# One quarter of the embedding's products placed in the first norm, with its weights loaded and split twice

### Which function is being tuned?

```python
qkv = x @ w_qkv + b_qkv                                  # 16 heads of 64, 2 key/value heads
...                                                      # sliding window of 128, learned sinks, ALiBi
x = layer_norm(ALPHA * x + attention @ w_o, ln1_g, ln1_b)
ple = (p @ ple_w) * sigmoid(x @ ple_gate_w + ple_gate_b) # p: 2048 x 256, ple_w: 256 x 1024
g, u = split(causal_depthwise_conv(x @ w_up, conv_w, conv_b))
ffn = (gelu(g) * u) @ w_down                             # inner width 2816
x = layer_norm(ALPHA * x + ffn + ple, ln2_g, ln2_b)
```

### What was edited?

Block 1 of half 0 (six products of 512 columns, a quarter of the embedding) leaves the attention's tail. A new unit `r`, the same weights as `p0`, comes between `p1` and `g0`; it is loaded and split a second time, its low part by GpSimd. The six products run in two groups of three, before and after the turn of the first normalised block, in place of a dummy product. The PSUM banks of the embedding and of the turned blocks are dealt anew, ScalarE copies the moved quarter out during the gates, and its high copy of `g2` and GpSimd's low part of `g2` move from before the norm to the gates.

```diff
--- before.py
+++ after.py
@@ -43,7 +43,7 @@
 LATE = 4
 BEHIND = 2
 ORDER = ([("k", 0), ("q", 0), ("v", 0)] + [("q", j) for j in range(1, PAIRS)] + [("p", 0)]
-         + [("o", n) for n in range(KT)] + [("p", 1)] + [("g", k) for k in range(KT)] + [("ug", 0), ("uu", 0)]
+         + [("o", n) for n in range(KT)] + [("p", 1), ("r", 0)] + [("g", k) for k in range(KT)] + [("ug", 0), ("uu", 0)]
          + [("ug", 1), ("uu", 1)]
          + [u for f in range(BEHIND, NF - LATE + BEHIND) for u in (("ug", f), ("uu", f), ("d", f - BEHIND))]
          + [u for f in range(NF - LATE + BEHIND, NF) for u in (("ug", f), ("uu", f))] + [("d", f) for f in range(NF - LATE, NF)])
@@ -53,7 +53,7 @@
 FIRST_ROW = 3328 // 4
 RAW = 6
 SPLIT = 6
-WARM_START, WARM_LN1 = 10, 1
+WARM_START = 10
 ACTS = LATE
 SUMS_FROM = 6
 RESIDUAL = [(half, b, part) for half in range(2) for b in range(2) for part in range(3)]
@@ -94,7 +94,7 @@
 
 def build(nc, first_in, pT_in, w_q, w_o, w_ple, w_gate, w_up, w_down, columns, tables, halo_tables, sinks,
           ln1_g, ln1_b, gate_b, ln2_g, ln2_b, out):
-    weights = {"q": lambda i: w_q[i - 1], "p": lambda i: w_ple[i], "o": lambda i: w_o[i], "g": lambda i: w_gate[i], "ug": lambda i: w_up[2 * i],
+    weights = {"q": lambda i: w_q[i - 1], "p": lambda i: w_ple[i], "r": lambda i: w_ple[0], "o": lambda i: w_o[i], "g": lambda i: w_gate[i], "ug": lambda i: w_up[2 * i],
                "uu": lambda i: w_up[2 * i + 1], "d": lambda i: w_down[i]}
 
     with ExitStack() as ctx:
@@ -227,7 +227,7 @@
         B_Q, B_S, B_PV, B_V, B_VT = (0, 1), ((2, 3), (4, 5)), (6, 7), 6, 7
         B_K = 4
         B_H, B_HS = 0, (0, 1)
-        B_O, B_X1, B_PLE, B_HALO = (0, 1), (1, 2), ((1, 7), (2, 3)), 3
+        B_O, B_X1, B_PLE, B_HALO = (0, 1), (2, 1), ((1, 3), (2, 1)), 3
 
         def rows_bank(b, half):
 
@@ -257,6 +257,10 @@
         def used(kind, i):
 
             return w_used, UNIT[kind, i] + 1
+
+        def ple_unit(i, b):
+
+            return UNIT["r", 0] if (i, b) == (0, 1) else UNIT["p", i]
 
         def low_done(u):
 
@@ -421,8 +425,6 @@
                 pe.wait_ge(v_ok, 1)
                 if j >= 2:
                     pe.wait_ge(o_lo, j - 1)
-                if j == PAIRS - 1:
-                    pe.wait_ge(ple_ok, 1)
                 for b in range(TB):
                     pe.wait_ge(probT_ok[b], j + 1)
                 for t, first, end in ((1, 0, TOK), (0, 0, P), (2, P, TOK)):
@@ -481,16 +483,12 @@
 
             def embed(i, b, k, terms=(0, 1, 2)):
 
-                u = UNIT["p", i]
-                if (b, k) == (0, 0) and 0 in terms:
+                u = ple_unit(i, b)
+                if k == 0 and 0 in terms and (i, b) != (1, 1):
                     pe.wait_ge(*low_done(u))
+                if (i, b, k) == (0, 0, 0):
                     pe.wait_ge(p_lo, 1)
-                    if i == 0:
-                        pe.wait_ge(h_read, 1)
-                if (i, b, k) == (0, 1, 0):
-                    pe.wait_ge(o_lo, PAIRS - 2)
-                if i == 1 and k == 0:
-                    pe.wait_ge(ple_ok, 2)
+                    pe.wait_ge(h_read, 1)
                 w = split[u % SPLIT]
                 for n in terms:
                     e, m = ((0, 0), (0, 1), (1, 0))[n]
@@ -498,7 +496,7 @@
                                      w[m][:, k * HALF:(k + 1) * HALF], start=(k, n) == (0, 0), stop=(k, n) == (1, 2),
                                      skip_group_check=True)
                 if k == 1:
-                    last.then_inc(w_used if b == TB - 1 else ple_ps, 1)
+                    last.then_inc(ple_ps if (i, b) == (1, 0) else w_used, 1)
 
             def keep_warm(n):
 
@@ -511,7 +509,7 @@
                     pe.wait_ge(h_lo, 1)
                     pe.wait_ge(o_lo, PAIRS - 2)
                 if n == 1:
-                    pe.wait_ge(ple_ok, TB)
+                    pe.wait_ge(ple_ok, 1)
                 if n >= 2:
                     pe.wait_ge(z_ok, n - 1)
                 stationary(UNIT["o", n], bank[B_O[n % 2]][:, 0:NQ], tokens(os_, 0, NQ), o_lo,
@@ -533,8 +531,8 @@
 
             def turn_x1(k):
 
-                if k == 1:
-                    pe.wait_ge(ple_ok, 2 * TB - 1)
+                if k <= 1:
+                    pe.wait_ge(ple_ok, 2 + k)
                 if k >= 2:
                     pe.wait_ge(x1_lo, k - 1)
                 if k in ZN_FIRST:
@@ -658,11 +656,10 @@
             scores(PAIRS - 1)
             for k in range(2):
                 embed(0, 0, k)
-            embed(0, 1, 0)
             turn_prob(PAIRS - 2)
-            embed(0, 1, 1)
+            turn_prob_block(PAIRS - 1, 0)
             halo_weigh_v()
-            turn_prob(PAIRS - 1)
+            turn_prob_block(PAIRS - 1, 1)
             halo_turn_o()
             turn_rden(PAIRS // 2 - 1)
             for i in (PAIRS - 2, PAIRS - 1):
@@ -679,9 +676,9 @@
             embed(1, 0, 1)
             for k in range(2):
                 embed(1, 1, k)
-            keep_warm(WARM_LN1)
-
+            embed(0, 1, 0)
             turn_x1(0)
+            embed(0, 1, 1)
             for k in range(KT):
                 gates(k)
                 if k + 2 < KT:
@@ -766,10 +763,10 @@
                 copy(oh[:, j, HALO:NQ], bank[B_PV[j % 2]][:, 0:TOK]).then_inc(o_hi, 1)
 
             def ple_out(i, b):
-                if b == 0:
-                    sc.wait_ge(ple_ps, i + 1)
+                if (i, b) == (1, 0):
+                    sc.wait_ge(ple_ps, 1)
                 else:
-                    sc.wait_ge(*used("p", i))
+                    sc.wait_ge(w_used, ple_unit(i, b) + 1)
                 copy(ple[:, b, i * HALF:(i + 1) * HALF], bank[B_PLE[i][b]][:, :]).then_inc(ple_ok, 1)
 
 
@@ -827,7 +824,6 @@
             exp_sink(PAIRS // 2 - 1)
             prob_out(PAIRS - 2)
             prob_out(PAIRS - 1)
-            ple_out(0, 1)
             sc.wait_ge(h_oT, 1)
             copy(oh[:, :, 0:HALO], bank[B_H][:, 0:HR].rearrange("p (t j) -> p j t", t=HALO)).then_inc(h_hi, 1)
             rden_out(PAIRS // 2 - 1)
@@ -838,7 +834,8 @@
             for n in range(2, KT):
                 high("o", n)
             high("p", 1)
-            for k in range(3):
+            high("r", 0)
+            for k in range(2):
                 high("g", k)
             ple_out(1, 0)
 
@@ -863,6 +860,9 @@
                 if k == 0:
                     normalise_z(2)
                     ple_out(1, 1)
+                if k == 1:
+                    ple_out(0, 1)
+                    high("g", 2)
                 if 1 <= k and k + 2 < KT:
                     high("g", k + 2)
                 if k == 2:
@@ -1300,7 +1300,7 @@
                     gp.wait_ge(p_hi, 1)
                     gp.tensor_tensor(ps_[1][:, :, :], p_raw[:, :, :], f32(ps_[0][:, :, :]), ALU.subtract).then_inc(p_lo, 1)
             spread_rden(PAIRS // 2 - 1)
-            lows(UNIT["o", 1], UNIT["g", 3])
+            lows(UNIT["o", 1], UNIT["g", 2])
             gp.wait_ge(ln1_var, 1)
             gp.tensor_tensor(rstd[:, :, 0], rstd[:, :, 0], mhalf[:, 0:TB], ALU.pow).then_inc(ln1_rstd, 1)
             def per_block(ap):
@@ -1309,7 +1309,7 @@
             def per_token(ap):
                 return ap.unsqueeze(1).to_broadcast([P, KT, HALO])
 
-            lows(UNIT["g", 3], UNIT["g", 5])
+            lows(UNIT["g", 2], UNIT["g", 5])
             gp.wait_ge(hz_mean, 1)
             gp.tensor_tensor(hz[:, :, :], x_raw[:, :, NK - NQ:NK - TOK], per_token(hmean[:, :]), ALU.subtract)
             gp.drain()
```

### Where does the old version spend its time?

The page is one execution under the profiler, slowest core; times in us unless marked ns, Lnnn a source line. Parts: engine busy times, 40 slices in busy tenths (PEclk is TensorE's granted clock), DMA queues, the critical chain, the costliest instruction groups (busy, mean ns, idle before and its releaser), DMA issues.

```text
span 319.0 us, 5876 instructions; the slowest of 8 cores (317.6 to 319.0 us)
## 1 busy us (share of the span) xinstructions
PE 308.9 (97%) x2225; PEld 284.5 (89%) x2225; DVE 204.4 (64%) x392; ACT 182.8 (57%) x329; POOL 180.8 (57%) x98
## 2 busy tenths in 40 slices
PE   8999999999998999999999999999999999999991
PEld 8889999779996888999999999999999999999981
DVE  2686767869976556355577666666666766663465
ACT  4658887787315639785555555555555555555400
POOL 1015747108930466999996566665555555598510
PEclk9999999999999999999999999999999999999999
DMA  7989916206394496565645555555545547354003
GB/s 192 292 289 298 275 61 197 68 3 180 98 294 155 115 261 212 151 187 197 199 135 197 199 199 199 197 199 197 197 156 179 193 145 257 96 183 183 0 2 132
DMA packets 16332, 55.57 MB, mean 174 GB/s; under 512 B 1952, under 2 KB 2096, under 8 KB 16304
## 3 DMA queue, kind: packets, MB, share of 16 engines
q1 hardware_dynamic: 16304, 55.19, 53.4%
HBM read 54.13 MB, written 1.05 MB: 173 GB/s over the span
## 4 chain that ended last, share of the span: by engine, by line
PE 89%; DMA 4%; SPq 3%; DVE 1%; ACT 1%; POOL 1%; DVEq 1%; issue 1%
PE bank L314 26%; PE bank L316 26%; PE bank L315 26%; DMA raw<-w_q 4%; PE bank L431 2%; PE bank L410 2%; PE bank L390 2%; SPq L283 1%; PE bank L497 1%; PE bank L526 1%; PE bank L564 1%; PE bank L444 1%; PE bank L543 1%; SPq L287 0%; POOL w4l L1273 0%
## 5 line engine op out<-in xcount | busy, mean ns | idle before, releaser
L889 ACT ACTIVATE tap<-bank,cols 128x256 f32<-128x256 f32 x44 | 24.9, 566 | 61.5 <-PE bank L316 61.5
L1209 DVE SCALAR_TENSOR_TENSOR tap<-bank,cols,tap 128x256 f32<-128x256 f32 x44 | 21.3, 483 | 54.4 <-ACT tap L889 54.4
L1276 POOL TENSOR_TENSOR w2l<-raw,w2h 128x1024 fp32r<-128x1024 f32 x14 | 35.6, 2546 | 24.8 <-ACT w2h L708 24.8
L1276 POOL TENSOR_TENSOR w5l<-raw,w5h 128x1024 fp32r<-128x1024 f32 x14 | 34.1, 2439 | 22.6 <-ACT w5h L708 22.6
L1276 POOL TENSOR_TENSOR w0l<-raw,w0h 128x1024 fp32r<-128x1024 f32 x13 | 32.3, 2488 | 13.0 <-ACT w0h L708 13.0
L1276 POOL TENSOR_TENSOR w3l<-raw,w3h 128x1024 fp32r<-128x1024 f32 x13 | 33.2, 2553 | 5.9 <-ACT w3h L708 5.9
L316 PE MATMUL bank<-x1h,w5l 128*128 128x258 f32 x88 | 24.9, 283 | 0.0
L315 PE MATMUL bank<-x1l,w5h 128*128 128x258 f32 x88 | 24.9, 283 | 0.0
L314 PE MATMUL bank<-x1h,w5h 128*128 128x258 f32 x88 | 24.8, 282 | 0.0
L1211 DVE SCALAR_TENSOR_TENSOR bank<-bank,cols,tap 128x256 f32<-128x256 f32 x44 | 21.7, 493 | 3.7 <-issue 0.4
L923 DVE TENSOR_TENSOR w4l<-raw,w4h 128x1024 fp32r<-128x1024 f32 x10 | 23.2, 2320 | 0.0
(11 more groups left out here) (351 smaller groups left out, 1061.4 us busy)
## 6 DMA issues: line engine op xcount, KB each, us to landing
raw<-w_up SPq DMA_DIRECT2D x44, 512.0 KB, 6.1
raw<-w_down SPq DMA_DIRECT2D x22, 512.0 KB, 5.0
raw<-w_o SPq DMA_DIRECT2D x8, 512.0 KB, 4.1
raw<-w_gate SPq DMA_DIRECT2D x8, 512.0 KB, 6.0
front<-first_in SPq DMA_DIRECT2D x8, 385.0 KB, 8.5
raw<-w_q SPq DMA_DIRECT2D x6, 512.0 KB, 14.1
raw<-w_ple SPq DMA_DIRECT2D x2, 512.0 KB, 5.5
g_b<-ln_g SPq DMA_DIRECT2D x2, 512.0 KB, 6.8
```

The lines of the kernel that those rows point to most:

```text
L889: sc.activation(tap[a][:, :], up_bank(kind, f)[:, HALO:NQ], ACT.Identity, scale=cols[:, c + 2:c + 3], bias=cols[:, c + 3:c + 4]).then_inc( ...
L1209: ve.scalar_tensor_tensor(tap[a][:, :], src[:, 1:1 + TOK], cols[:, c + 1:c + 2], tap[a][:, :], ALU.mult, ALU.add)
L1276: gp.tensor_tensor(w[1][:, :], raw[u % RAW][:, :], f32(w[0][:, :]), ALU.subtract).then_inc(w_lo_gp, 1)
```

### How fast was the old version?

| | before |
|---|---|
| lowest time | 320.71 us |
| profiled execution, its own time | 320.84 us |
| span of its slowest core (core 5) | 319.0 us |
| spans of the eight cores | 317.6 to 319.0 us |
| mean granted TensorE clock, eight cores | 0.992 to 0.998 of full |
| TensorE busy | 308.9 us (97%) |
| VectorE, ScalarE, GpSimd busy | 64%, 57%, 57% |
| moved by DMA | 55.57 MB, mean 174 GB/s |
| half 0 of the embedding, block 1 | two groups of three products, from 63.07 and 64.79 us; starts 0.23 us apart |
| half 1 of the embedding | 95.17 to 98.47 us, with a turn between |
| turn of the first normalised block | 99.38 us, first gate product 100.49 us |

### What happened to the run time?

The edit cost 0.61% of the run time.

The changed kernel took 322.68 us (median of 11 runs) beside 320.72 us for the kernel before (10 runs): ratio 1.0061, 95% interval 1.0046 to 1.0076, slower by about 2.0 us. One disturbed run of each (354.65 and 355.83 us) is left out of the ratio. The profiled execution took 323.35 us, 0.7 us above that median, with spans of 318.7 to 321.6 us; its slowest core shows more than the usual loss.

A forecast was written before the change was run, and what follows sets the result against it. TensorE, busy 97% of the span, was taken to bound the kernel. 320.8 - 0.5 (tail) + 1.2 (last output projection) + 0.4 (halo's squares) = 321.9 us, shaded to 321.7 us, range 319.9 to 323.3 us.

The forecast's parts named there:

- Only about half a microsecond is won in the tail.: Attention's tail: six products, about 1.4 us, leave; the reciprocals' turn then waits for its operand, so only about 0.5 us is won.
- The moved products cost nothing in the first norm.: First norm: the products stand where TensorE waited for the normalised rows and the first block, so they cost nothing.
- VectorE waits for g1, a stall of about 1.2 us.: Last output projection: VectorE waits for the second gate unit's late copy; statistics come 1.4 us later, TensorE stalls about 1.2 us.
- an early landing: Strongest way to the other side: g1's weights land early enough, or VectorE's queue catches up; neither stall appears, 320.3 us.
- The halo's squares come late and cost 0.4 us.: Gates: ScalarE's copies and GpSimd's split delay the halo's squares about 0.9 us; TensorE waits 0.4 us.
- The sum, 321.9 us, shaded to 321.7.: Whole kernel: 320.8 - 0.5 + 1.2 + 0.4 = 321.9 us, shaded slightly to 321.7 us, 0.3% slower.
- the shading for luck in the landing: Whole kernel: the sum of 321.9 us lowered to 321.7 us for luck in the load's landing.

### Why was the prediction right or wrong?

**Main cause of the outcome: a place in the order, not a product.** The new weight unit moves each gate unit one buffer on. g1 now gets the buffer of the last-but-two output projection (o5), so its high copy cannot begin until TensorE is through with that projection, and on five of the eight cores of the profiled execution its weights landed later still. VectorE stands before g1's subtraction, and behind it wait the statistics that the turn of block 6 needs. TensorE, which never waited there before, stood still for 1.1 to 2.0 us. With g1's low part handed to GpSimd and all else of the change in place, the wait was gone and the kernel took 320.77 us, as long as the kernel before (ratio 0.9999); with the unit alone and no product moved it took 322.22 us (1.0046).

- *"Only about half a microsecond is won in the tail."* Right: six products 0.23 us apart, 1.4 us, left the tail, and 0.55 us came back. The turn of the reciprocals had 0.59 us of slack behind its operand (67.71 less 67.12); now it has 0.06 us. The first three of the moved products started from 63.30 us on in the kernel before, the other three from 64.79 us on; 63.07 us is the start of the product ahead of them, and the length of six is the same.
- *"The moved products cost nothing in the first norm."* Right: from the turn of block 7 to the first gate product it is 4.64 us with them and without them. They fill two waits of 0.7 and 0.5 us, which the kernel before had there and the changed kernel has not.
- *"VectorE waits for g1, a stall of about 1.2 us."* The mechanism is right and 1.2 us is its least value: the stretch from the first output projection to the turn of block 6 grew by 1.2 us on three cores of the profiled execution, by 1.4 to 2.1 us on the five others. The reason given was too narrow. The prediction took the landing of g1's weights as the limit, as core 5 showed it; on cores 0, 3 and 4 nothing waited for a DMA, and the copy waited for o5's buffer. There VectorE stood still for 0.73 us (core 3), and its subtraction took 1.80 instead of 1.22 us beside one of GpSimd's, a cost that the prediction did not count; on core 5 it stood still for 2.21 us and subtracted alone. So an early landing could not have saved it, and a late one adds to it. The Trainium skill, "PSUM — Partial Sum Buffer", section "Engine vs sequencer instructions", says that the queues of ScalarE, VectorE and GpSimd are strictly first in, first out; the trace agrees: VectorE idled 0.73 us (core 3) and 2.21 us (core 5) ahead of statistics whose inputs were ready.
- *"The halo's squares come late and cost 0.4 us."* Right in place: +0.41 us up to the squares, of which about 0.35 us is that wait. Missed: another 0.10 us, for TensorE starts the next gate product 0.24 instead of 0.14 us after the halo's product. With the extra unit alone neither loss appeared.
- *The sum, 321.9 us, shaded to 321.7.* This is the step that failed, and the term in it that was too small is the 1.2 us for the wait in the last output projection. It was read from one core and added to the time of the slowest of eight. For a typical core the terms hold: the median core's span went from 318.3 us (16 runs of the kernel before, of a later session) to 319.4 us, +1.1, as forecast. The slowest core's went from 318.9 to 320.9 us, +2.0, and the time with it (+1.96 us, where +1.0 was forecast; 322.68 us lies in the range given, but the change is twice as large as forecast). In place of 1.2 us the slowest core of the profiled execution lost 2.1 us up to the turn and 1.4 us more at the lower clock behind it. Here the length of the wait varied from core to core, and the slowest core paid more than the usual length; and the shading for luck in the landing went against the evidence, as the landing could only lengthen the wait.

What stays open is how the extra 0.9 us of the slowest core divides. On the slowest core of the profiled execution, the wait cost 0.9 us more than the 1.2 us forecast, and the half clock behind it 1.4 us. Of the changed kernel's executions in that comparison, the one of 354.65 us left out, eleven have spans on record. In five of them the slowest core had a mean clock under 0.992; they took 323.1 us on average, and the six without such a core 322.3 us, still 1.6 us above the kernel before. So a low clock goes with about 0.8 us in some executions, but only one of the five was traced, and that the fall follows this wait is shown for that one alone. In a later session no core of the changed kernel had so low a clock, and it took 322.41 us, 1.7 us above the kernel before: its slowest core stood at +1.7 and its median core at +1.3 us. With dummy products in the wait it took 322.59 us there, and 321.94 us in another session. In the profiled execution of that later session the slowest core had the shortest wait, 1.1 us, but it had come to its first embedding product 1.7 us after core 3. What comes ahead of the change can thus set the slowest core without any low clock.

### What carries over to other kernels?

Where weights pass through a ring of buffers in a fixed order, one more entry changes the buffer, the load and the earliest copy of every entry behind it. Before adding one, look for an in-order engine that meets a later entry early: what stands behind that instruction is what will wait. And when the metric is the slowest of several cores, size a wait that hangs on a DMA by its spread over the cores and not by one of them.

### What did the runs show of the hardware that was not expected?

- The granted clock fell to 0.50 after TensorE had stood still for 1.96 us on one core, and did not fall after 1.75 and 1.76 us on two others of the same execution; it was back at 1.00 some three microseconds later.
- The subtraction of 128x1024 float32 took VectorE 1.22 us alone, and GpSimd 2.4 us at its shortest. Where two of them overlapped, either could take up to 3.5 us, and the order decided which: the one that started second grew by the time of the overlap less 0.06 to 0.17 us, in all 243 such overlaps on the eight cores of the changed kernel, and VectorE's, where it started first, kept its 1.22 us. On core 3 two pairs started 0.02 us apart, once with VectorE first and once with GpSimd first:

```profile
111.37 1.22 DVE L923 TENSOR_TENSOR w2l<-raw,w2h 128x1024 fp32r<-128x1024 f32 x1
111.39 3.45 POOL L1276 TENSOR_TENSOR w3l<-raw,w3h 128x1024 fp32r<-128x1024 f32 x1 [1.48 <-ACT w3h L705]
...
162.30 2.41 POOL L1276 TENSOR_TENSOR w3l<-raw,w3h 128x1024 fp32r<-128x1024 f32 x1
162.32 3.47 DVE L923 TENSOR_TENSOR w2l<-raw,w2h 128x1024 fp32r<-128x1024 f32 x1
```

The Trainium skill, "GPSIMD Engine Reference", section "Specifications", says that the two share their SBUF interfaces, with contention when a VectorE instruction has two SBUF inputs; the traces agree.
- A wait cost more than its own length: on every core the gate product behind the halo's product followed it after 0.24 us, where it had followed after 0.14 us when nothing had waited.
